# Expert stage: the loads of the modulation tiles moved from SyncE's queue to GpSimd's

**Trace summary.** The page is one execution under the profiler, slowest core; times in us unless marked ns, Lnnn a source line. Parts: engine busy times, 40 slices in busy tenths (PEclk is TensorE's granted clock), DMA queues, the critical chain, the costliest instruction groups (busy, mean ns, idle before and its releaser), DMA issues. The chain is left out here.

```text
span 2621.6 us, 41925 instructions
## 1 busy us (share of the span) xinstructions
PE 2560.7 (98%) x14626; PEld 2219.6 (85%) x14626; DVE 1975.9 (75%) x2684; ACT 1422.2 (54%) x1823; POOL 0.2 (0%) x4
## 2 busy tenths in 40 slices
PE   9999999999999999999999999999999999999998
PEld 5798888897888888888788999878888888888887
DVE  6688368896787777776655655558889898898897
ACT  4654242385544444444543434547777777776775
POOL 0000000000000000000000000000000000000000
PEclk8999999999999999999999999999999999999999
DMA  8432335525788878786433665349999999999996
GB/s 339 153 99 102 124 107 146 158 81 167 241 296 298 299 268 286 253 293 204 132 116 121 184 181 165 129 153 360 351 363 358 340 373 339 352 356 345 361 348 228
DMA packets 223744, 627.14 MB, mean 239 GB/s; under 512 B 15345, under 2 KB 23569, under 8 KB 223377
## 3 DMA queue, kind: packets, MB, share of 16 engines
q1 hardware_dynamic: 223632, 625.64, 69.1%
HBM read 619.29 MB, written 6.29 MB: 239 GB/s over the span
## 5 line engine op out<-in xcount | busy, mean ns | idle before, releaser
L3541 DVE TENSOR_TENSOR wide_low<-wide,wide_high 128x2048 fp32r<-128x2048 f32 x288 | 657.5, 2290 | 97.5 <-ACT wide_high L3416 95.8
L3416 ACT ACTIVATE wide_high<-wide 128x2048 fp32r<-128x2048 f32 x288 | 552.3, 1919 | 199.6 <-PE bank L3269 118.6
L229 DVE TENSOR_TENSOR expert_tile_low<-slot,expert_tile_high 128x1024 fp32r<-128x1024 f32 x216 | 263.8, 1223 | 121.8 <-ACT expert_tile_high L221 118.0
L221 ACT ACTIVATE expert_tile_high<-slot 128x1024 fp32r<-128x1024 f32 x216 | 227.3, 1054 | 182.9 <-PE bank L238 64.0
L3265 PE MATMUL bank<-wide_high,xg_high 128*128 128x512 f32 x768 | 302.8, 394 | 1.0 <-DVE xg_low L3493 1.0
L3266 PE MATMUL bank<-wide_high,xg_low 128*128 128x512 f32 x768 | 299.5, 390 | 0.0
L3269 PE MATMUL bank<-wide_low,xg_high 128*128 128x512 f32 x768 | 205.7, 390 | 0.0
L237 PE MATMUL bank<-h_high,expert_tile_high 128*128 128x256 f32 x704 | 173.5, 284 | 0.0
L238 PE MATMUL bank<-h_low,expert_tile_high 128*128 128x256 f32 x704 | 172.6, 283 | 0.0
L1997 PE MATMUL bank<-expert_tile_high,act_hi 128*128 128x512 f32 x512 | 161.4, 397 | 11.1 <-DVE act_lo L2148 11.1
L3269 PEld LDWEIGHTS bank<-wide_low,xg_high 128*128 128x128 f32 x768 | 144.1, 188 | 30.5 <-DVE wide_low L3541 0.2
(11 more groups left out here) (559 smaller groups left out, 5115.0 us busy)
## 6 DMA issues: line engine op xcount, KB each, us to landing
wide<-in_moe_gu SPq DMA_DIRECT2D x192, 1024.0 KB, 5.9
wide<-in_moe_d SPq DMA_DIRECT2D x96, 1024.0 KB, 6.6
slot<-in_peer_u SPq DMA_DIRECT2D x128, 512.0 KB, 4.4
slot<-in_peer_v SPq DMA_DIRECT2D x128, 512.0 KB, 4.5
slot<-in_w_in SPq DMA_DIRECT2D x72, 512.0 KB, 3.6
picked_or_ada<-in_ada_w SPq DMA_DIRECT2D x48, 512.0 KB, 5.1
ada_slot<-in_ada_w SPq DMA_DIRECT2D x48, 512.0 KB, 4.8
slot<-in_ffn_gu SPq DMA_DIRECT2D x48, 512.0 KB, 3.6
```

The source lines that it names most:

```text
L221: core.nc.scalar.activation(self.tile_hi[:, place % 2], core.slot[u][:], ACT.Copy).then_inc(self.hi_ready.sem, 1)
L229: core.nc.vector.tensor_tensor(self.tile_lo[:, place % 2], slot[:], self.tile_hi[:, place % 2].bitcast(F32), ALU.subtract)\
L3416: nc.scalar.activation(w_hi[n % NB][:].rearrange("p c n -> p (c n)"), wide[n % U][:], ACT.Copy).then_inc(hi_ready.sem, 1)
L3541: nc.vector.tensor_tensor(w_lo[n % NB][:].rearrange("p c n -> p (c n)"), wide[n % U][:], w_hi[n % NB][:].rearrange("p c n -> p (c n)").bit ...
```

**Old kernel.**

- median of 3 runs (lowest, highest): 2622.86 us (2622.57, 2624.65)
- the profiled execution, and its span: 2623.38 us, 2621.6 us
- mean granted TensorE clock: 0.991 of full speed
- busy share: TensorE, VectorE, ScalarE, GpSimd: 98%, 75%, 54%, 0%
- time in DMA packets, share of 16 engines: 69.1%, all from SyncE's queue
- L2173, L2175: VectorE on one modulation tile: 748 ns, 1280 ns
- expert rounds with three modulation tiles: about 732 to 930 us
- expert rounds with two modulation tiles: about 930 to 1205 us

**Task.**

```python
# first block, peer(): top 16 of 16384 experts for each of 8 heads, with weights g
act = jax.nn.gelu(jnp.einsum('thkd,td->thk', expert_u[idx], t))
return jnp.einsum('thk,thkd->td', g * act, expert_v[idx])

# second block, for each layer l of 2
mod = jax.nn.silu(c) @ ada_w[l] + ada_b[l]        # (1024) @ (1024, 6 * 1024)
```

**Change tried.** The 96 loads of modulation tiles leave SyncE's stream. GpSimd gets a stream of its own, in which each load has the same waits as before (`weigh_steps` for tiles 0 and 1, `summed`, and `column` where t % 8 == 1) and nothing else. They signal two new semaphores, `ada_here_0` and `ada_here_1`; the old `side_landed` count only the loads of early activations, which stay on SyncE, and `add_tile` on VectorE waits for the new ones. What is loaded, where it lands, and the order of all work on TensorE, VectorE and ScalarE are unchanged.

```diff
--- before.py
+++ after.py
@@ -1913,6 +1913,7 @@
     geled, weighed, weigh_steps, act_high = (core.count(n) for n in ("expert_gelu", "expert_weighed", "weigh_steps", "act_high_made"))
     halver = Halver(core, ctx, "expert")
     side_landed = [core.count(f"ada_landed_{w}") for w in range(2)]
+    ada_here = [core.fresh(f"ada_tile_here_{w}") for w in range(2)]
     stored = [core.count(f"early_stored_{k}") for k in range(STAGES)]
     summed, column, added = core.count("ada_rows_summed"), core.fresh("ada_columns_made"), core.count("ada_added")
     S = DEPTH_2 * 6
@@ -1934,14 +1935,6 @@
 
         @block.sync
         def _(sp):
-            def load_ada(t):
-                if t < SIDE:
-                    if t >= 2:
-                        sp.wait_ge(summed.sem, summed.at(t - 1))
-                    if t > 1 and t % C == 1:
-                        sp.wait_ge(column.sem, column.at(t // C))
-                    sp.dma_start(slots[t % 2][:], ada[t]).then_inc(side_landed[t % 2].sem, 16)
-
             def load_group(g, k):
                 sp.dma_start(slots[k][:], early[:, bass.ds(g * (4 * N), 4 * N)]).then_inc(side_landed[k].sem, 16)
 
@@ -1949,13 +1942,8 @@
 
                 order = (a["peer_v"][E + 2 * j - 1], a["peer_u"][E + 2 * j + 1], a["peer_v"][E + 2 * j],
                          a["peer_v"][E + 2 * j + 1] if last else a["peer_u"][E + 2 * j + 2])
-                now = side_tiles(j - 1)
                 for u, tile in enumerate(order):
                     halver.reload(sp, u, B0 + j, tile)
-                    if len(now) == 3 and u > 0:
-                        load_ada(now[u - 1] + 2)
-                    if len(now) == 2 and u % 2:
-                        load_ada(now[u // 2] + 2)
 
             for k in range(STAGES):
                 sp.wait_ge(stored[k].sem, stored[k].at(0))
@@ -1969,16 +1957,23 @@
                         load_group(g * 2 + (2 + r // 4), r // 4)
             for r in range(4):
                 halver.reload(sp, E - 4 + r, 0, a["peer_v"][E - 4 + r])
-            sp.wait_ge(weigh_steps.sem, weigh_steps.at(E - 4))
-            load_ada(0)
             for r, tile in enumerate((a["peer_u"][E], a["peer_u"][E + 1], a["peer_v"][E], a["peer_u"][E + 2])):
                 halver.reload(sp, E + r, 0, tile)
-            sp.wait_ge(weigh_steps.sem, weigh_steps.at(E))
-            load_ada(1)
             for j in range(1, PAIRS):
                 refill(j, j == PAIRS - 1)
             for u in range(U):
                 halver.reload(sp, TOTAL + u, 0, a["w_in_2"][u])
+
+        @block.gpsimd
+        def _(pool):
+            for t in range(SIDE):
+                if t < 2:
+                    pool.wait_ge(weigh_steps.sem, weigh_steps.at(E - 4 + 4 * t))
+                else:
+                    pool.wait_ge(summed.sem, summed.at(t - 1))
+                if t > 1 and t % C == 1:
+                    pool.wait_ge(column.sem, column.at(t // C))
+                pool.dma_start(slots[t % 2][:], ada[t]).then_inc(ada_here[t % 2].sem, 16)
 
         @block.tensor
         def _(pe):
@@ -2165,7 +2160,7 @@
 
                 c = t % C
                 base = 16 * (GROUPS // 2)
-                dve.wait_ge(side_landed[t % 2].sem, side_landed[t % 2].at(base + 16 * (t // 2 + 1)) + g * (16 * C // 2))
+                dve.wait_ge(ada_here[t % 2].sem, ada_here[t % 2].at(16 * (t // 2 + 1)) + g * (16 * C // 2))
                 if t > 0:
                     dve.wait_ge(summed.sem, summed.at(t) + g * C)
                 row, by = slots[t % 2][:], core.c2s[:, c, :]
@@ -2243,7 +2238,8 @@
     for u in range(U):
         core.landed[u].passed(16 * (TOTAL // U))
     for w in range(2):
-        side_landed[w].passed(16 * (GROUPS // 2 + SIDE // 2))
+        side_landed[w].passed(16 * (GROUPS // 2))
+        ada_here[w].passed(16 * (SIDE // 2))
     for s, k in ((geled, P - E + 1), (weighed, P), (weigh_steps, P), (act_high, P), (summed, SIDE), (column, S), (added, DEPTH_2),
                  (strips_set, 2), (strips_kept, 1), (turned, 1)):
         s.passed(k)
```

**Forecast.** TensorE was taken as the bound, its long stalls hanging on the row sum, not SyncE's queue. The terms 1.6 - 0.63 + 1.85 + 0.4 = +3.2 us gave 2626.1 us, range 2619.5 to 2638.

**Effect.** Change in run time: +0.46%.

| | before | after |
|---|---|---|
| median (lowest, highest), four runs each, same chip | 2622.72 us | 2635.91 us (2632.29, 2636.86) |
| ratio, 95% interval | | 1.0046 (1.0034 to 1.0057) |
| profiled execution, and its span | 2623.38, 2621.6 us | 2635.57, 2632.5 us |

The kernel became slower by 13.2 us, 0.5%. The span of the profiled execution grew by 10.9 us, and this is the number that the sum of the prediction (+3.2) has to be held against. The change takes five lines out above the places of interest, so L2175 of before is L2170 now, L2148 is L2143, L2014 is L2009, L1997 is L1992, L2003 is L1998; GpSimd's load is L1976.

What follows compares the result with a forecast made beforehand.

Steps and rivals of the forecast that it cites:

- The likeliest case: Whole kernel, with E from 0.4 to 1.0 us: 2624 to 2628 us, sum 2626.1; chance 0.40.
- E: Extra time from release to landing of a load begun by GpSimd instead of SyncE: 0.8 us, bounded by 0 and 3.2.
- (c): VectorE's loop becomes the bound, at the wait for the third tile in rounds with three: +11, 2634 us; chance 0.28.
- (d): GpSimd's loads are held up while VectorE runs an operation with two SBUF inputs: +15, 2638 us; chance 0.12.
- What bounds the kernel: TensorE, 98% busy; three expert-stage stalls, 7.97 us together, wait for act_lo; the two long ones hang on the row sum.
- Rival (a): The stalls were the queue's, so the change gives back up to 7.97 us: 2614.9 us; chance 0.07.
- two queues on the same DMA engines: Loads of SyncE and GpSimd side by side carry the same bytes: 0, with -0.3 to +0.5 us for a single tight load.
- tile 25: Column load before the stall at 839: tile 26 comes in time, -1.20 us, shrunk by E to -0.63.
- tiles 17 and 41: Column loads behind the two long TensorE stalls: E lands fully on the path, 2 x 0.8 = +1.6 us.
- the clock and what stands behind the two long stalls: Stall at 803 grows to 3.1 us, so a second fall of the granted clock: +1.85 us, between 0 and 1.85.
- the other rounds: Third modulation tile in rounds with three has the shortest budget: +0.4 us, between 0 and 1.1.
- The rounds with two tiles: About 930 to 1205 us: column load has 1.9 us to spare, above E, so 0; TensorE keeps its 275 us.

Runs made afterwards that it cites:

- the held and the let-go loads: Held: column loads by GpSimd, SyncE waiting until each landed, 2640.77 us; let-go: kernel before, column loads two or three places further back on SyncE, 2623.38 and 2630.44 us.
- The parts: Kernel before with only the 12 column loads begun by GpSimd, 2638.09 us; with only the 84 other loads by GpSimd, 2628.89 us.
- the first of the kernels that only load: Whole computation left out, 512 KB loads begun one, two or three at a time on SyncE, GpSimd or ScalarE; alone on SyncE 3.3 us.

**Why the prediction was right or wrong.**

The measured time, 2635.91, lies inside the range of 2619.5 to 2638, near its upper end. The likeliest case, 2626.1 and no change, didn't come; slower, at 0.40, did. That it lies inside is in part luck: the upper part of the range was there for a longer E or for VectorE holding GpSimd up, rivals (c) and (d), and neither happened. Step by step:

**What bounds the kernel** held. The stalls belong to the row sum's chain: the loads left the queue and the two long stalls stayed, and with the row sum earlier the stage is shorter by 7.95 us, against the 7.97 that the stage was said to be able to give back. Rival (a) is out.

**E, the price of GpSimd**: 0.8 us was taken, 0.75 measured where nothing else is under way. At tile 17 the way from the end of the row sum to VectorE's use grew from 3.66 to 4.46 us, by 0.80.

**The step that failed is the last of the sum**, two queues on the same DMA engines, which "will carry the same bytes: 0, with -0.3 to +0.5 for a single tight load", and with it the sentence that the expert loads' being earlier is "worth nothing by itself". The bytes are the same, their times are not. The prediction had seen that SyncE issues nothing from 790.20 to 798.01 and that the column loads have the shortest flight there is, and didn't join the two: they were short because of that silence, as the held and the let-go loads show. Nobody waits for the expert loads, so bringing them forward could win nothing; but they could be in the way. The same way at tile 25 grew by 3.85 us, from 3.72 to 7.57, and at tile 41 by 1.95, from 3.78 to 5.73.

By the terms of the sum, each measured from the timelines of before and after:

| | predicted | measured |
|---|---|---|
| tiles 17 and 41 | +1.6 | 0.80 + 1.95 = +2.75 |
| tile 25 | -0.63 | +3.33 |
| the clock and what stands behind the two long stalls | +1.85 | 2.38 + 2.41 - 2.75 = +2.04 |
| the other rounds | +0.4 | 0.76 + 1.51 + 0.16 + 0.30 = +2.73 |
| sum, us | +3.2 | +10.85 |

In the third row 2.38 and 2.41 are what rounds 5 and 13 lost together with the half behind each (1.52 + 0.86 and 2.64 - 0.23), of which the 2.75 of the first row are the later use. It was sized well: the granted clock fell behind both stalls now, where before it had fallen behind the second alone. It fell a third time, behind the stall at tile 25 (0.50 from 843 to 846), which the prediction didn't have; that is some 0.8 of the 3.33. The table by stretch of after, behind the first stall, the clock third from the right:

```profile
805.00:806.00 1.00, 1.00 (x4) 0.77 (x3) 1.00 (x2) 0.00 (x0) 0.00 (x0) 0.55 0.87 160
806.00:807.00 1.00, 1.00 (x4) 0.81 (x3) 1.00 (x3) 0.23 (x1) 0.00 (x0) 0.50 0.95 373
```

**Tile 25** has the wrong sign. Tile 26 did come in time, as forecast (VectorE doesn't wait for it, its wait of 1.25 us in the earlier trace rows is gone), but the tile before it lost 3.85 us, and the stall moved from act_lo to L229 and L242.

**The other rounds** lost 2.7 us instead of 0.4, and again by single late loads, not evenly: 1.51 of it in round 11, where tile 35, an ordinary one, took 7.16 us from its begin to its use instead of 4.67. Rival (c) had the place, VectorE's wait for a modulation tile, and near enough the sum (+11), but by a constant E of 1.5; where nothing else is under way E is 0.75. That flights grow by the traffic is shown for the column loads. For tile 35 it is only argued, and the 84 others as a whole don't show it: their mean flight went from 5.16 to 5.31 us, no more than GpSimd's own 0.2, and their longest from 7.0 to 8.2.

**The rounds with two tiles** kept their 275 us, as forecast; one column load of 6.3 us made VectorE wait 1.94 there, and TensorE 0.30.

Of the signs listed, these came: VectorE's waits for modulation tiles grew (from 21.2 us to 33.0); SyncE has no wait for the row sum; TensorE stands above 3 us at tiles 17 and 41; the clock falls at both. These didn't: a load of ada_slot landed after 3.7 us, not after 4.3 at the earliest, and the stall at 839 grew. In the waits of after, 732 to 940 (total, times, longest), the largest group answers to the 15.2 us of the earlier trace rows:

```profile
DVE ada_sums L2170 <- DMA ada_slot<-in_ada_w: 25.5, 7, 7.4
```

Open: how the 10.85 us divide between GpSimd's own 0.75 us and the traffic, and which neighbour makes a load late: loads with like neighbours flew 4.7 to 7.6 us. The parts interact (19.3 us apart, 13.2 together), so no subtraction of runs gives it. The 2.3 us by which the medians differ more than the spans lie in part outside the span of the profiled executions, 3.07 us after against 1.78 before, and in part in the spread of the runs; no run looked into it.

**What to carry to other kernels.**

A wait at the head of a DMA queue does two things: it delays what stands behind it, and it clears the DMA engines for what stands in it. Before freeing a queue, ask not only who waits for the loads behind the wait, but which tight load they will run beside: look at what is under way when it begins and at what another queue begins within a microsecond of it, and at whether its flight is the shortest there is. The DMA share just ahead is a hint and no more: 0.00 went with 4.2 to 4.5 us, and 0.93 with 3.5, in the kernel with the column loads left on SyncE. When a load is late because of what releases it, move the release; here a row sum of four matmuls put 2.8 us earlier gave 8.9 us where the change of queues cost 13.2.

**What the runs showed of the hardware.**

A load of 512 KB takes 3.3 us alone on SyncE and 3.5 on GpSimd, and 5.8 to 5.9 on a second queue, of either kind tried, with a SyncE load about 1.5 us ahead and one just behind; in the same place on SyncE's own queue, 4.7. So a second queue gave the load no precedence here: it gave up the order that one queue has.

The end of a load can trail far behind the rest of it. In the first of the kernels that only load, in a step with two loads by GpSimd and one by SyncE, the table by stretch (VectorE, GpSimd, clock, DMA share, GB/s) stays at a share of 0.06 to 0.08, about what one engine of the 16 makes, for over a microsecond before the load lands at 562.64:

```profile
560.50:561.00 0.50, 0.50 (x1) 0.00 (x0) 1.00 0.06 25
561.00:561.50 0.50, 0.50 (x2) 0.00 (x0) 1.00 0.06 25
561.50:562.00 0.50, 0.50 (x1) 0.00 (x0) 1.00 0.08 33
```

Stretches of 0.75 us and more with one or two DMA engines at work are in every kernel here, also in those with all loads on SyncE (six in 500 us of the kernel before, the longest 1.35 us). Why they come wasn't found.
